# The products of the cached K pages with the query, on GpSimd as one multiply for a whole page

## The chip, the cores and the metric

The kernel runs on one core of one Trainium2 chip, as one program of five engines with their own instruction streams: TensorE (PE), VectorE (DVE), ScalarE (ACT), GpSimd (POOL) and SyncE (SP, which only issues DMAs here). The engines meet at semaphores that the kernel's author sets by hand. The metric is the device time of one execution in microseconds, as the median of the runs.

## The reference

One layer of a decoder, for a prompt of 256 tokens and for 8 sample sequences of one token each, with the same weights. What matters here is the sample sequences' block-sparse attention over their cached past: 1024 tokens in 8 pages of 128 tokens, 8 heads of 128.

```python
k_past = cache_k[l][page_table].reshape(DB, past_len, A_HEADS, A_DH)   # DB = 8 samples, past_len = 1024
...
ks = kbh[b_ix, h_ix, sel].astype(jnp.float32)
s_sel = jnp.einsum('bqhd,bhqsjd->bhqsj', qf, ks) * scale
```

For each sample, each past token and each head, the kernel needs the dot product of 128 elements of the key with 128 of the query. It computes them for all 8 pages (the block scores need all of them as well), 8 samples x 8 pages x 8 heads = 512 columns of 128 products. After them come block choice, softmax and the product with the V pages. Around this stand a SwiGLU, the combined input projection, retention, attention to a memory, three gated branch projections, the output projection and a second SwiGLU, all fp32.

## The kernel before

**Weights.** Each matrix is streamed in units of 128 x 8 x 256 fp32 (1 MB, 2048 elements a partition; half units of 0.5 MB have 1024). SP loads a unit into one of four buffers `raw`; ACT writes a rounded copy `splitH` (L502); DVE writes the rest, `splitL = raw - splitH` (L508, the "split"); PE multiplies with three matmuls for each 128x128 tile (L535 to L537).

**The gate loop.** The three gated branches are three rounds r = 0, 1, 2 of `split_gates`, each with 4 bodies of 2 steps c, so 8 steps. A step has four units: two full ones (columns of `w_gate`) and two half ones (the branch projection). The 8 samples' past is worked in beside them, a sample for each step: the K pages in round 0, the V pages in round 1. Round 2 has no pages. Between rounds 0 and 1 stands the softmax of the samples.

**The order on DVE in a step of round 0.** Half split, pages 0 and 1; half split, pages 2 and 3; full split of the next step's unit 0, pages 4 and 5; full split of the next step's unit 1, pages 6 and 7; the copy of the 64 score columns (L1329) and the gate product (L1298). A page (`dve_page`, L1314) is eight `tensor_tensor_reduce` of 128x128, one for each head: they multiply the page `kvA` by the query `qBA` (one row, broadcast by DMA to all partitions), leave the product in `kvA` and put the sum into a column of `Sb`. In the profile each is a CUSTOM_DVE and a short READ_ACCUMULATOR row.

**The pages.** `kvA` has four slots; page g is in slot g % 4. SP's order for each unit: wait until the split has freed the unit's raw buffer, load the next unit, then for two pages each wait until the slot is used (`kv_used`) and load it (`sp_page`, L451; its landing raises `page_full`). So SP, too, comes to a page's load only behind a split and behind the products four pages earlier.

**POOL.** Its stream is some memsets at the start, DMAs to and from scratch memory (L1450 to L1508), two all-reduces over partitions for the softmaxes (`pool_softmax`, L1182) and the reload of x (L1513). Between the last bias DMA (L1508) and the second all-reduce it has nothing to do.

Of the kernel before, what the change touches and what calls it, by code (L numbers as in the profile page):

```python
# [23 lines left out]
ALU = mybir.AluOpType  # L24
ACT = mybir.ActivationFunctionType
AX = mybir.AxisListType

P = 128
D_MODEL, SEQ, DEC, PAST, PAGE = 2048, 256, 8, 1024, 128
A_HEADS, A_DH, MOBA_BLOCK, MOBA_TOPK, T5_BUCKETS, T5_MAX_DIST = 8, 128, 256, 3, 32, 128  # L30
# [8 lines left out]
NPAGES = PAST // PAGE  # L39
# [56 lines left out]
def build(nc, d, o, sem, PS, block):  # L96
# [6 lines left out]
    def at(name, shape, offset, dt=F32):  # L103
        return nc.alloc_sbuf_tensor_at(name, [P, *shape], dt, offset=base + offset)
# [90 lines left out]
    kvA = at("kvA", [4, BR_W], A_MID)  # L195
    qBA = at("qBA", [2, BR_W], A_MID + 16384)
    pvSum = at("pvSum", [2, BR_W], A_MID + 16384)
    DEC_A = A_MID + 24576
    Sb = at("Sb", [2, NPAGES, A_HEADS], A_EV + 4 * ROWT)
# [75 lines left out]
    kv_used = [sem(f"kv_used{s}") for s in range(4)]  # L275
    page_full = [sem(f"page_full{s}") for s in range(4)]
    q_in = [sem(f"q_in{s}") for s in range(2)]
    qb_in = [sem(f"qb_in{s}") for s in range(2)]
    kq_ready = sem("kq_ready")
    gate_ps, sum_ps, d_sb, d_exp, d_max, d_maxall, d_logit = map(sem, (  # L280
# [89 lines left out]
    def wait_count(eng, s, n):  # L370

        if not (isinstance(n, int) and n <= 0):
            eng.wait_ge(s, n)
# [806 lines left out]
    def pool_softmax(pool, K):  # L1180
        pool.wait_ge(d_max, K.q + 1)
        nc.gpsimd.partition_all_reduce(K.t["mx"][:, :, :].rearrange("p b h -> p (b h)"),  # L1182
                                       K.t["mp"][:, :, :].rearrange("p b h -> p (b h)"), P,
                                       bass.bass_isa.ReduceOp.max).then_inc(d_maxall, 1)
# [129 lines left out]
    def dve_page(dve, i, c, g):  # L1314

        s = g % 4
        n0 = DKA.base // 4
        if g == 0:
            dve.wait_ge(q_in[c], i * 16 + 16)
            wait_count(dve, s_in_place, i * 2 + (c - 1))  # L1320
        dve.wait_ge(page_full[s], i * 64 + 16 * (2 * c + g // 4 + 1))
        for h in range(A_HEADS):
            k = kvA[:, s, h * P:(h + 1) * P]
            last = nc.vector.tensor_tensor_reduce(k, k, qBA[:, c, h * P:(h + 1) * P], 1.0, 0.0,  # L1324
                                                  ALU.mult, ALU.add, Sb[:, c, g, h:h + 1])
        last.then_inc(kv_used[s], 1)
        if g == NPAGES - 1:
            dve.wait_ge(kv_used[s], i * 4 + (n0 + 2 * c + 2))
            nc.vector.tensor_copy(DA["S"][:, bass.ds(i * 2 + c, 1), :, :], Sb[:, c:c + 1, :, :]  # L1329
                                  ).then_inc(s_in_place, 1)  # L1330

    def dve_value_page(dve, i, c, g):

        s = g % 4
        n0 = DKA.base // 4 + DEC * NPAGES // 4
        if g == 0:
            nc.vector.tensor_copy(Sb[:, c:c + 1, :, :], DA["L"][:, bass.ds(i * 2 + c, 1), :, :]
                                  ).then_inc(p_in_place, 1)
            dve.wait_ge(p_in_place, i * 2 + (c + 1))
        else:  # L1340
            before = DVE_PAGES[DVE_PAGES.index(g) - 1]
            dve.wait_ge(kv_used[before % 4], i * 4 + (n0 + 2 * c + before // 4 + 1))
        dve.wait_ge(page_full[s], i * 64 + 16 * (DEC * NPAGES // 4 + 2 * c + g // 4 + 1))
        if g == 0:
            last = nc.vector.tensor_tensor(
                pvSum[:, c, :].rearrange("p (h e) -> p h e", h=A_HEADS),
                kvA[:, s, :].rearrange("p (h e) -> p h e", h=A_HEADS),
                Sb[:, c, g, :].unsqueeze(2).to_broadcast([P, A_HEADS, P]), ALU.mult)
        else:
            for h in range(A_HEADS):  # L1350
                acc = pvSum[:, c, h * P:(h + 1) * P]
                last = nc.vector.scalar_tensor_tensor(acc, kvA[:, s, h * P:(h + 1) * P], Sb[:, c, g, h:h + 1],  # L1352
                                                      acc, ALU.mult, ALU.add)
        last.then_inc(kv_used[s], 1)
# [92 lines left out]
    @block.gpsimd  # L1447
    def _(pool):
        nc.gpsimd.memset(ones[:, :], 1.0).then_inc(ones_set, 1)
        pool.dma_start(ptab[0:1, :], d["page_table"]).then_inc(pt_in, 16)  # L1450
        pool.wait_ge(pt_in, 16)

        pool.wait_ge(turn_out, turns_until("mem_kv"))
        pool.dma_start(o["mem_k_prompt"].rearrange("(t p) c -> p t c", p=P), mkTok[:, :, :]).then_inc(stored, 16)
        pool.dma_start(o["mem_v_prompt"].rearrange("(t p) c -> p t c", p=P), mvTok0[:, :, :]).then_inc(stored, 16)
        pool.dma_start(scratch["mv"].rearrange("(t p) c -> p t c", p=P), mvTok0[:, :, :]).then_inc(kept, 16)
        pool.dma_start(scratch["mkT"], mkT0[:, :, :].rearrange("p a c -> p (a c)")).then_inc(kept, 16)
        pool.wait_ge(kept, 32)
        pool.wait_ge(stored, 32)

        pool.wait_ge(set_free[0], B_IN)
        pool.wait_ge(set_free[1], B_IN)
        pool.dma_start(scratch["x"], xT[:, :, :].rearrange("p a c -> p (a c)")).then_inc(x_kept, 16)

        pool.dma_start(cosT[:, :], d["cos"]).then_inc(rot_in, 16)
        pool.dma_start(sinT[:, :], d["sin"]).then_inc(rot_in, 16)
        pool.dma_start(kdecay[:, :, :], d["kdecay"]).then_inc(decay_in, 16)
        pool.dma_start(decay[:, :, :], d["decay"]).then_inc(decay_in, 16)
        pool.wait_ge(turn_out, turns_until("r"))
        pool.dma_start(scratch["vr"], vrS[0:DEC, :]).then_inc(kept, 16)  # L1470
        pool.wait_ge(kept, 48)
        for h in range(R_HEADS):
            pool.wait_ge(s_out, h + 1)
            pool.dma_start(o["ret_state_prompt"][h].rearrange("(t p) e -> p t e", p=P),
                           st[:, h % 2, :, :]).then_inc(st_sent[h % 2], 16)
        pool.wait_ge(st_sent[0], 32)
        pool.wait_ge(st_sent[1], 32)

        pool.wait_ge(r_all_done, 1)
        pool.dma_start(mkT[:, :, :].rearrange("p a c -> p (a c)"), scratch["mkT"]).then_inc(mk_in, 16)  # L1480
        pool.dma_start(mvTok[:, :, :], scratch["mv"].rearrange("(t p) c -> p t c", p=P)).then_inc(mk_in, 16)
        pool.wait_ge(turn_out, turns_until("m"))
        pool.dma_start(scratch["qm"], qmS[0:DEC, :]).then_inc(kept, 16)
        pool.wait_ge(kept, 64)
        pool_softmax(pool, DKM)

        pool.wait_ge(m_done, 1)
        pool.dma_start(t5w[0:T5_BUCKETS, :], d["t5_table"]).then_inc(t5_in, 16)
        pool.dma_start(bkp[0:T5_BUCKETS, :], d["bucket_prompt"]).then_inc(t5_in, 16)
        pool.dma_start(bkd[0:T5_BUCKETS, :], d["bucket_decode"]).then_inc(t5_in, 16)  # L1490
        pool.wait_ge(t5_ready, 1)
        pool.dma_start(scratch["t5"], t5row[0:A_HEADS, :].unsqueeze(1).to_broadcast([A_HEADS, P, 2 * SEQ])
                       ).then_inc(kept, 16)
        pool.wait_ge(kept, 80)
        pool.wait_ge(turn_out, turns_until("a"))
        pool.dma_start(o["v_prompt"].rearrange("(t p) c -> p t c", p=P), vaTok[:, :, :]).then_inc(stored, 16)
        pool.dma_start(o["k_prompt"].rearrange("(t p) c -> p t c", p=P), kaTok[:, :, :]).then_inc(stored, 16)
        pool.dma_start(o["k_sample"], rows[0:DEC, 0, :]).then_inc(stored, 16)
        pool.dma_start(o["v_sample"], rows[0:DEC, 1, :]).then_inc(stored, 16)
        pool.dma_start(scratch["qa"], rows[0:DEC, 2, :]).then_inc(kept, 16)  # L1500
        for h in range(A_HEADS):
            if h >= 2:
                pool.wait_ge(a_p, M_HEADS + h - 1)
            for it in range(2):

                diag = bass.AP(tensor=scratch["t5"].tensor, offset=h * P * 2 * SEQ + SEQ - 1 - it * P,
                               ap=[[2 * SEQ - 1, P], [1, SEQ]])
                pool.dma_start(bias[:, h % 2, it, :], diag).then_inc(bias_in[h % 2], 16)  # L1508
        pool.wait_ge(kept, 96)
        pool.wait_ge(stored, 96)  # L1510
        pool_softmax(pool, DKA)
        pool.wait_ge(merge_step, 8 + 3 * 8)
        pool.dma_start(xT[:, :, :].rearrange("p a c -> p (a c)"), scratch["x"]).then_inc(x_back, 16)  # L1513
        pool.wait_ge(x_back, 16)
# [275 lines left out]
```

## Time and profile before

| What | Value |
|---|---|
| Median of 3 runs | 3212.56 us (3212.06 to 3214.41) |
| Profiled execution, span from first to last instruction | 3206.6 us; no time of its own is given beside the span |
| PE, DVE, ACT, POOL busy over the span | 2874.9, 1581.3, 1079.9, 27.5 us |
| Round 0 of the gate loop (K pages) | 1722 to 1896 us |
| DMA over the span, in round 0 | 185 GB/s, 361 GB/s |

The profile is of one execution. A row's duration is from the start to the end of an instruction; on DVE the next one starts some 0.1 us before the end of the one in front of it, so the distance of starts is the better measure of a row of many. Shares of busy time are means over stages with different limits; what a stage is worth is read in the stage.

### The profile page before, as it was taken

The page shows a single profiled execution, that of the slowest core. Times are in us where ns is not written, and L with a number is a line of the kernel's source. Part 1 is how long each engine was busy: PE and PEld are TensorE (multiplying, and loading weights), DVE is VectorE, ACT ScalarE, POOL GpSimd, SP SyncE. Part 2 cuts the span into 40 slices and gives each one's busy share as a digit, 9 for nine tenths or more (in the row PEclk, how much of TensorE's full clock was granted, in tenths as well). Part 3 has the DMA queues.
Part 4 walks back from the last instruction along what each step waited for, and adds up shares of the span by engine and source line. Part 5 has one row for each costly group of instructions (what it writes and reads, how often), then busy time and mean ns, then how long its engine had stood idle before and what let it go on. Part 6 is the DMA issues. An engine that isn't in the chain of part 4 may idle for free. (4 is left out here: it accounts for less than half of the span.)

```text
span 3206.6 us, 53713 instructions
## 1 busy us (share of the span) xinstructions
PE 2874.9 (90%) x22369; PEld 2825.6 (88%) x22369; DVE 1581.3 (49%) x2708; ACT 1079.9 (34%) x846; POOL 27.5 (1%) x51
## 2 busy tenths in 40 slices
PE   6989999999988985988927859999979999999997
PEld 5989999999988975878916859999979999999996
DVE  3354444444455535351306988855444444444444
ACT  3434333333343332230313323323333433333333
POOL 0000000000000000000010000000000000000000
PEclk8999999999999995795969979989989999999999
DMA  4545555555564645565536978855635555555552
GB/s 163 188 163 180 175 183 183 182 175 181 167 187 145 183 135 184 193 226 170 171 64 237 364 254 295 294 184 183 198 118 178 178 182 184 180 174 183 184 155 82
DMA packets 499164, 593.69 MB, mean 185 GB/s; under 512 B 12104, under 2 KB 471112, under 8 KB 497760
## 3 DMA queue, kind: packets, MB, share of 16 engines
q1 hardware_dynamic: 485824, 564.44, 53.6%
q0 software_dynamic: 4912, 19.35, 2.1%
q10 hardware_dynamic: 8320, 8.39, 0.7%
q8 instruction: 76, 1.25, 0.2%
q14 instruction: 32, 0.26, 0.0%
HBM read 569.82 MB, written 22.32 MB: 185 GB/s over the span
## 5 line engine op out<-in xcount | busy, mean ns | idle before, releaser
L508 DVE TENSOR_TENSOR splitL<-raw,splitH 128x2048 fp32r<-128x2048 f32 x464 | 1011.5, 2182 | 1253.7 <-ACT splitH L502 1245.0
L535 PE MATMUL PS<-hH,splitH 128*128 128x264 f32 (+1 forms) x4864 | 1399.6, 288 | 85.5 <-DVE splitL L508 39.1
L502 ACT ACTIVATE splitH<-raw 128x2048 fp32r<-128x2048 f32 x464 | 845.7, 1828 | 1781.1 <-PE PS L537 1757.0
L536 PE MATMUL PS<-hL,splitH 128*128 128x264 f32 (+1 forms) x4864 | 1393.7, 287 | 0.0
L537 PE MATMUL PS<-hH,splitL 128*128 128x264 f32 (+1 forms) x4864 | 1392.5, 286 | 0.0
L535 PEld LDWEIGHTS PS<-hH,splitH 128*128 128x128 f32 x4864 | 933.5, 192 | 90.2 <-issue 60.8
L536 PEld LDWEIGHTS PS<-hL,splitH 128*128 128x128 f32 x4864 | 934.0, 192 | 0.0
L537 PEld LDWEIGHTS PS<-hH,splitL 128*128 128x128 f32 x4864 | 929.2, 191 | 0.0
L535 PE MATMUL PS<-hidH,splitH 128*128 128x264 f32 x1408 | 402.6, 286 | 7.3 <-DVE hidL L640 7.2
L536 PE MATMUL PS<-hidL,splitH 128*128 128x264 f32 x1408 | 399.9, 284 | 0.0
L537 PE MATMUL PS<-hidH,splitL 128*128 128x264 f32 x1408 | 399.4, 284 | 0.0
L535 PEld LDWEIGHTS PS<-hidH,splitH 128*128 128x128 f32 x1408 | 265.8, 189 | 11.3 <-issue 8.4
L536 PEld LDWEIGHTS PS<-hidL,splitH 128*128 128x128 f32 x1408 | 266.0, 189 | 0.0
L537 PEld LDWEIGHTS PS<-hidH,splitL 128*128 128x128 f32 x1408 | 264.8, 188 | 0.0
L1324 DVE CUSTOM_DVE_ANT_0 kvA<-kvA,qBA 128x128 f32<-128x128 f32 x512 | 111.3, 291 | 3.3 <-DMA kvA<-cache_k 3.3
L1352 DVE SCALAR_TENSOR_TENSOR pvSum<-kvA,Sb,pvSum 128x128 f32<-128x128 f32 x320 | 87.5, 348 | 1.1 <-DMA kvA<-cache_v 0.5
L535 PE MATMUL PS<-mgH,splitH 128*128 128x264 f32 x256 | 73.9, 289 | 6.4 <-DVE splitL L508 4.9
L536 PE MATMUL PS<-mgL,splitH 128*128 128x264 f32 x256 | 73.5, 287 | 0.0
L537 PE MATMUL PS<-mgH,splitL 128*128 128x264 f32 x256 | 73.4, 287 | 0.0
L909 PE MATMUL PS<-qrT,state 128*128 128x1 f32 x256 | 54.9, 352 | 19.2 <-DVE state L893 19.2
L909 PEld LDWEIGHTS PS<-qrT,state 128*128 128x128 f32 x256 | 54.8, 333 | 19.7 <-issue 15.4
L705 PE MATMUL PS<-EV,ones 128*128 128x264 f32 (+1 forms) x160 | 42.9, 434 | 19.5 <-ACT EV L688 19.5
(272 smaller groups left out, 1866.5 us busy)
## 6 DMA issues: line engine op xcount, KB each, us to landing
raw<-ffn_w SPq DMA_DIRECT2D x240, 1024.0 KB, 5.1
raw<-w_in SPq DMA_DIRECT2D x64, 1024.0 KB, 5.6
raw<-w_gate SPq DMA_DIRECT2D x48, 1024.0 KB, 5.6
kvA<-cache_k SPq DMA_DIRECT2D x64, 512.0 KB, 7.2
kvA<-cache_v SPq DMA_DIRECT2D x64, 512.0 KB, 5.8
raw<-ffn_w SPq DMA_DIRECT2D x32, 768.0 KB, 4.6
raw<-w_mem_kv SPq DMA_DIRECT2D x16, 1024.0 KB, 5.4
raw<-w_out SPq DMA_DIRECT2D x16, 1024.0 KB, 5.4
```

The source lines that it names most:

```text
L502: nc.scalar.activation(splitH[:, s, tiles, :], raw[:, u, 0:nk, :], ACT.Copy).then_inc(hi_ready, 1)
L508: nc.vector.tensor_tensor(splitL[:, s, tiles, :], raw[:, u, 0:nk, :], splitH[:, s, tiles, :].bitcast(F32), ALU.subtract).then_inc(split_re ...
L535: nc.tensor.matmul(out, w_hi, H[:, k, 0:n], start=first, stop=False)
L536: nc.tensor.matmul(out, w_hi, L[:, k, 0:n], start=False, stop=False)
L537: last = nc.tensor.matmul(out, w_lo, H[:, k, 0:n], start=False, stop=final)
L705: last = nc.tensor.matmul(PS[:, 7, 0:n], ones[:, :], EV[:, 4 * (r % 2) + k, 0:n], start=r == 0 and k == 0, stop=r == 3 and k == 3)
L909: last = nc.tensor.matmul(PS[:, p % 2, 2 * h + et:2 * h + et + 1], state[p][:, h, dt, et * P:(et + 1) * P], qrT[:, 2 * h + dt, bass.ds(i * ...
L1324: last = nc.vector.tensor_tensor_reduce(k, k, qBA[:, c, h * P:(h + 1) * P], 1.0, 0.0, ALU.mult, ALU.add, Sb[:, c, g, h:h + 1])
L1352: last = nc.vector.scalar_tensor_tensor(acc, kvA[:, s, h * P:(h + 1) * P], Sb[:, c, g, h:h + 1], acc, ALU.mult, ALU.add)
```

## The change

POOL gets a new loop, `pool_key_products`, placed in its stream behind the bias DMAs and in front of the second all-reduce. For each of the 64 pages it waits for the page (and for the query at a sample's first page) and multiplies the whole page by the broadcast query in one `tensor_tensor` of 128x1024, in place in `kvA`; each raises the new semaphore `key_prod`. DVE no longer waits for page and query, but for `key_prod`, and sums the page in one `tensor_reduce` over the 128 elements of each head into the 8 columns of `Sb`. The sum, as the products before, frees the slot.

```diff
--- before.py
+++ after.py
@@ -275,6 +275,7 @@
     kv_used = [sem(f"kv_used{s}") for s in range(4)]
     page_full = [sem(f"page_full{s}") for s in range(4)]
     q_in = [sem(f"q_in{s}") for s in range(2)]
+    key_prod = sem("key_prod")
     qb_in = [sem(f"qb_in{s}") for s in range(2)]
     kq_ready = sem("kq_ready")
     gate_ps, sum_ps, d_sb, d_exp, d_max, d_maxall, d_logit = map(sem, (
@@ -1316,18 +1317,23 @@
         s = g % 4
         n0 = DKA.base // 4
         if g == 0:
-            dve.wait_ge(q_in[c], i * 16 + 16)
             wait_count(dve, s_in_place, i * 2 + (c - 1))
-        dve.wait_ge(page_full[s], i * 64 + 16 * (2 * c + g // 4 + 1))
-        for h in range(A_HEADS):
-            k = kvA[:, s, h * P:(h + 1) * P]
-            last = nc.vector.tensor_tensor_reduce(k, k, qBA[:, c, h * P:(h + 1) * P], 1.0, 0.0,
-                                                  ALU.mult, ALU.add, Sb[:, c, g, h:h + 1])
-        last.then_inc(kv_used[s], 1)
+        dve.wait_ge(key_prod, i * 16 + (8 * c + g + 1))
+        nc.vector.tensor_reduce(Sb[:, c, g, :], kvA[:, s, :].rearrange("p (h e) -> p h e", h=A_HEADS),
+                                AX.X, ALU.add).then_inc(kv_used[s], 1)
         if g == NPAGES - 1:
             dve.wait_ge(kv_used[s], i * 4 + (n0 + 2 * c + 2))
             nc.vector.tensor_copy(DA["S"][:, bass.ds(i * 2 + c, 1), :, :], Sb[:, c:c + 1, :, :]
                                   ).then_inc(s_in_place, 1)
+
+    def pool_key_products(pool):
+
+        for b in range(DEC):
+            pool.wait_ge(q_in[b % 2], 16 * (b // 2 + 1))
+            for g in range(NPAGES):
+                pool.wait_ge(page_full[g % 4], 16 * (2 * b + g // 4 + 1))
+                nc.gpsimd.tensor_tensor(kvA[:, g % 4, :], kvA[:, g % 4, :], qBA[:, b % 2, :],
+                                        ALU.mult).then_inc(key_prod, 1)
 
     def dve_value_page(dve, i, c, g):
 
@@ -1508,6 +1514,7 @@
                 pool.dma_start(bias[:, h % 2, it, :], diag).then_inc(bias_in[h % 2], 16)
         pool.wait_ge(kept, 96)
         pool.wait_ge(stored, 96)
+        pool_key_products(pool)
         pool_softmax(pool, DKA)
         pool.wait_ge(merge_step, 8 + 3 * 8)
         pool.dma_start(xT[:, :, :].rearrange("p a c -> p (a c)"), scratch["x"]).then_inc(x_back, 16)
```

On POOL before, behind the bias DMAs (`bias<-scratch_t`), the second all-reduce follows at once (`A_mx<-A_mp`, the maximum of the samples' scores):

```order
L1508 DMA bias<-scratch_t 128x256 [waits a_p]
L1508 DMA bias<-scratch_t 128x256
L1182 ISA A_mx<-A_mp 128x64 [waits d_max,stored,kept]
L1513 DMA xT<-scratch_x 128x4224 [waits merge_step]
L1784 UNCONDITIONAL_BRANCH [waits x_back]
```

On POOL now, at the same place (a bare ISA row loads the code of the next kind of instruction; 64 multiplies in all):

```order
L1514 DMA bias<-scratch_t 128x256 [waits a_p]
L1335 ISA
L1335 TENSOR_TENSOR kvA<-kvA,qBA 128x1024 [waits q_in0,page_full0,stored,kept]
L1335 TENSOR_TENSOR kvA<-kvA,qBA 128x1024 [waits page_full1]
...
L1183 ISA
L1183 ISA A_mx<-A_mp 128x64 [waits d_max]
L1520 DMA xT<-scratch_x 128x4224 [waits merge_step]
```

The multiplies stand in POOL's gap, each behind the landing of its page, and a second load of code stands in front of the all-reduce.

On DVE before, the first two splits of round 0 and the pages behind them (a page is eight pairs of rows; the wait stands at its first):

```order
L508 TENSOR_TENSOR splitL<-raw,splitH 128x1024 [waits hi_ready,x_kept]
L1324 ISA kvA,Sb<-kvA,qBA 128x128 [waits page_full0,q_in0]
L1324 ISA Sb 128x1
...
L1324 ISA kvA,Sb<-kvA,qBA 128x128 [waits page_full1]
...
L508 TENSOR_TENSOR splitL<-raw,splitH 128x1024 [waits hi_ready]
L1324 ISA kvA,Sb<-kvA,qBA 128x128 [waits page_full2]
```

On DVE now, the whole first step:

```order
L509 TENSOR_TENSOR splitL<-raw,splitH 128x1024 [waits hi_ready,x_kept]
L1322 TENSOR_REDUCE Sb<-kvA 128x8 [waits key_prod] x2
L509 TENSOR_TENSOR splitL<-raw,splitH 128x1024 [waits hi_ready]
...
L509 TENSOR_TENSOR splitL<-raw,splitH 128x2048 [waits hi_ready]
L1322 TENSOR_REDUCE Sb<-kvA 128x8 [waits key_prod] x2
L1326 COPY A_S<-Sb 128x64 [waits kv_used3]
L1299 TENSOR_TENSOR accT<-EV,PS 128x528 [waits sig_ready]
```

The splits stand where they stood; 32 rows of products between two of them became two sums, each behind POOL instead of behind a DMA.

## Rows read from the trace of the kernel before

**Rows 1.** The profile's page: span, busy times, and DVE over 40 slices

```profile
span 3206.6 us, 53713 instructions
PE 2874.9 (90%) x22369; PEld 2825.6 (88%) x22369; DVE 1581.3 (49%) x2708; ACT 1079.9 (34%) x846; POOL 27.5 (1%) x51
...
DVE  3354444444455535351306988855444444444444
```

**Rows 2.** Windows, round 0: length, busy by engine (instructions), clock, DMA share, GB/s

```profile
core 0: us, PE busy (x) PEld busy (x) DVE busy (x) ACT busy (x) POOL busy (x), PEclk, DMA share, GB/s
...
1722.00:1896.00 174.00, 139.92 (x1094) 137.40 (x1092) 169.29 (x1072) 62.16 (x55) 0.00 (x0) 0.95 1.01 361
```

**Rows 3.** Timeline of DVE in round 0: start us, us, line, instruction

```profile
1722.30 1.23 DVE L508 TENSOR_TENSOR splitL<-raw,splitH 128x1024 fp32r<-128x1024 f32 x1 [9.89 <-ACT splitH L502]
1723.49 0.29 DVE L1324 CUSTOM_DVE_ANT_0 kvA<-kvA,qBA 128x128 f32<-128x128 f32 x1
...
1725.19 0.29 DVE L1324 CUSTOM_DVE_ANT_0 kvA<-kvA,qBA 128x128 f32<-128x128 f32 x1
...
1895.94 0.70 DVE L1298 TENSOR_TENSOR accT<-EV,PS 128x528 f32 x1
```

**Rows 4.** Chain of waits that ended last, in order of time: start us, us

```profile
1741.58 0.39 SPq L394
1742.15 8.50 DMA kvA<-cache_k
1750.68 0.29 DVE kvA L1324
...
1908.36 1.08 DVE A_mp L1145
```

**Rows 5.** Waits in 1712 to 1896: who waited for whom, us, times, longest

```profile
PE PS L535 <- DVE splitL L508: 22.3, 11, 3.2
...
DVE kvA L1324 <- DMA kvA<-cache_k: 3.3, 6, 1.0
```

**Rows 6.** Groups on DVE by shape: count, busy us, mean ns, idle before

```profile
L508 DVE TENSOR_TENSOR splitL<-raw,splitH 128x2048 fp32r<-128x2048 f32 x416 | 953.6, 2293 | 1225.1 <-ACT splitH L502 1216.3 <-DMA xT<-scratch_x 8.7
...
L508 DVE TENSOR_TENSOR splitL<-raw,splitH 128x1024 fp32r<-128x1024 f32 x48 | 57.9, 1221 | 28.6 <-ACT splitH L502 28.6
...
L1345 DVE TENSOR_TENSOR pvSum<-kvA,Sb 128x1024 f32<-128x1024 f32 x8 | 9.8, 1226 | 0.8
...
L998 DVE TENSOR_REDUCE MX<-sqb 128x1 f32<-128x256 f32 x16 | 6.2, 412 | 0.1
...
L998 DVE TENSOR_REDUCE MX<-sqb 128x1 f32<-128x128 f32 x8 | 2.3, 286 | 0.3
...
L1160 DVE TENSOR_REDUCE A_se<-A_L 128x64 f32<-128x512 f32 x1 | 1.1, 1068 | 0.8 <-ACT A_eo L1177 0.8
```

**Rows 7.** Timeline of POOL: two memsets, the last bias DMAs, the second all-reduce

```profile
0.23 0.10 POOL L1778 MEMSET const-float32-0.0<- 128x1 f32 x1 [0.23 <-issue]
...
0.71 0.20 POOL L1449 MEMSET ones<- 128x128 f32 x1 [0.29 <-POOLq L1778]
...
1698.51 1.06 POOL L1508 DMA_DIRECT2D bias<-scratch_t  x2 [2.63 <-DVE sqb L989]
1909.63 0.52 POOL L1182 PARTITION_ALL_REDUCE A_mx<-A_mp  x1 [210.06 <-DVE A_mp L1145]
```

**Rows 8.** DMA in 1712 to 1896: GB/s in 40 slices; landing of K pages

```profile
GB/s 135 357 375 389 372 334 372 383 355 330 361 357 380 352 374 328 370 368 341 381 376 372 391 336 371 378 386 350 352 327 361 364 369 361 380 362 383 330 279 371
...
kvA<-cache_k SPq DMA_DIRECT2D x64, 512.0 KB, 7.2
```

**Rows 9.** Timeline of PE behind an idle stretch

```profile
1777.83 0.39 PE L535 MATMUL PS<-hH,splitH 128*128 128x264 f32 x1 [2.69 <-DVE splitL L508]
...
1778.80 0.42 PE L535 MATMUL PS<-hH,splitH 128*128 128x264 f32 x1
...
1779.02 0.42 PE L536 MATMUL PS<-hL,splitH 128*128 128x264 f32 x1
```

## The prediction

> **What bounds the kernel now.** I read the page's totals and slices first [rows 1]. Over the whole span PE is the busy engine (90%) and VectorE (DVE) has slack (49%), but the slices show a short stretch in which DVE stands at eight and nine tenths. It holds the work that the change touches, so the averages say nothing about it.
>
> The table of windows [rows 2] puts edges on it: from 1722 to 1896 us, the eight samples' K pages, one step of the gate loop for each sample. In 174.0 us DVE is busy 169.3 us (97%), PE 139.9 us (80%), POOL nothing, and the DMA engines have a share of 1.01 at 361 GB/s. So two things are full at once, DVE and the DMA. From the first split at 1722.30 to the end of the last gate product at 1895.94 + 0.70 [rows 3] the stage lasts 174.3 us, 21.8 us a step.
>
> The chain of waits [rows 4] says which of the two ends last: it alternates between a page on its way (8.50 us at 1742.15) and DVE's own work (page products and splits). DVE waits for pages 3.3 us in all, PE for DVE's splits 22.3 us [rows 5]. DVE is the bound by a small margin, and the DMA engines are just behind it. That is the first thing that tells against a large gain: whatever DVE gives up, the DMA engines at a share of 1.00 do not.
>
> **The change, removed.** A page costs DVE eight products of 128x128 that start 0.21 us apart, 1723.49 to 1725.19 for one page [rows 3]: 1.70 us. There are 64 pages (eight for each of eight samples): 64 x 1.70 = 109 us of the stage's 174. The wait for the page and for the query's broadcast move with them to POOL.
>
> **Added on DVE.** One sum of 128x1024 into eight values for each page. The nearest rows are L998's sums over consecutive elements, 286 ns for 128 and 412 ns for 256 [rows 6]: 0.98 ns an element, so 286 + 896 x 0.98 = 1.17 us. The other end is L1160, 1068 ns for 512 elements (2.09 ns each, 2.1 us a page). It reads with a stride, the page does not; I take 1.17. DVE's step is then, by L508's two shapes [rows 6], 2 x 1.22 + 2 x 2.29 = 7.0 us of splits, 8 x 1.17 = 9.4 of sums, and 0.7 for the gate product [rows 3]: 17.1 instead of 21.8. Read alone this is a gain of 4.7 us a step.
>
> **Added on POOL.** 64 multiplies of 128x1024 in fp32. No row shows POOL computing on two operands; it does nothing but memsets, two all-reduces and DMA issues. Its memsets [rows 7] take 0.10 us for one element and 0.20 for 128, so one stream of elements goes at 0.83 ns each and 1024 take 0.95 us. A multiply has three streams. All beside each other: 0.95; the two reads one after the other and the write beside them: 0.1 + 2 x 0.85 = 1.8; all three in turn: 2.65. DVE does a product of this very shape in 1.23 us (L1345 [rows 6]). I take the middle of the last two memset figures, 2.2 us, since two reads and a write are what the instruction has to move, and keep 1.23 and 2.65 as ends. Eight of them are 17.6 us in a step of 21.8.
>
> The Trainium skill (GPSIMD Engine Reference, Performance versus the Vector engine) gives 4497 ns for a GpSimd add of two 128x2048 fp32 operands and 2293 ns for VectorE's. The trace agrees for VectorE (L508 at 128x2048, 2293 ns [rows 6]) and shows nothing for GpSimd; half of the first, 2.25 us as an estimate, would make the forecast below 3249.
>
> **Does a multiply run beside a split?** DVE's splits read two SBUF operands (raw and splitH), as the multiply does. No row shows POOL reading anything beside DVE, so both ends are open. Side by side, POOL's 17.6 us hide in the step. In turns, port time adds up: 8 x 2.2 + 7.0 = 24.6 us, and each of the four splits of a step costs a hand-over; the nearest row is A_mp's end at 1908.36 + 1.08 to POOL's A_mx at 1909.63 [rows 4, 7], 0.19 us. 24.6 + 4 x 0.19 = 25.4 us. The sums have one operand and I let them lie beside POOL's work. I take the turns, because a multiply and a split both want two operands at once and because the DVE order leaves POOL no window of its own: every split stands between two pairs of sums, each of which waits for POOL.
>
> The Trainium skill (SBUF — State Buffer, Who interferes with whom) says that VectorE and GpSimd share a pair of ports, that a VectorE instruction with two SBUF inputs and a GpSimd instruction that reads SBUF exclude each other for a whole instruction, and that a `tensor_reduce` does not take part. No run here shows it yet; by it the sum is the one in turns, without it the side-by-side one.
>
> **The waits.** DVE now waits on key_prod before each sum, and behind that wait stand the next split, and behind it PE and the SP queue (the next load into that raw buffer). A slot's round trip gets longer: SP's issue 0.6 (1742.15 - 1741.58 [rows 4]), the landing 7.2 [rows 8], and now multiply 2.2, sum 1.17 and two hand-overs 0.4 instead of a product of 1.70. That is 11.6 us for each half of a step, where a half now takes 10.9 and a half in turns 12.7. So it is covered in the turns case and costs up to 0.7 x 16 = 11 us side by side.
>
> **Ends of the stage.** The first multiply is in front of the first sum (2.2 + 0.2), and behind the last multiply stands one sum alone (1.17 + 0.2): 4 us once. POOL's two code switches (the bare ISA rows) cost nothing: the first falls into the time after the last bias DMA at 1698.51 + 1.06 [rows 7], 22 us before the first split; the second into the 12 us from the stage's end to A_mx [rows 3, 7]. Without that cover each would stand in the open, at a price that no row gives. POOL's later work (A_mx, x's reload) is behind the products but not late.
>
> **The sum.** (25.4 - 21.8) x 8 = 29, and 4: +33 us. The profiled span is 3206.6 us; the median of the runs is 3212.56, 6.0 us more, which lies around the span and stays. 3206.6 + 33 + 6.0 = 3245.6, so 3246.
>
> **Rivals.**
> - *Side by side* (0.22): POOL does not hold up the splits. Then the DMA share of 1.00 keeps the step at 21.8, and what is left is the 4 us at the ends and part of the 11 us of the round trip (7.2 us of landing hold some queueing that a longer step would take away). +4 to +15, 3221 as a value. For it: 17.6 us of POOL work fit into 21.8. Against: nothing in the trace.
> - *A longer multiply or sum* (0.15): multiply 2.65 in turns makes 8 x 2.65 + 7.0 + 0.8 = 29.0, +58 + 4: 3274. A sum of 2.1 us puts DVE alone at 7.0 + 16.8 + 0.7 = 24.5, so close to the ports' 25.4 that the two no longer hide each other; between 0 and 3 us a step, up to 3270.
> - *DVE's relief counts* (0.05), the faster side. Side by side, and the DMA engines take more: the busiest pieces of the stage move 391 GB/s in place of 361 [rows 8], so 174.3 x (1 - 361/391) = 13 us could go, 3200. It decides if a page comes back in under 10.9 us. The 4.7 us a step that DVE gives up are not to be had beyond that.
> - *PE's clock* (0.03): behind an idle 2.69 us at 1777.83 the matmuls start 0.22 us apart (1778.80, 1779.02), the 1.2 GHz level [rows 9]. A step has 144 matmuls (96 for two wide units, 48 for two half ones), 31.7 us at that pace. If longer waits held the low level, PE would bound the stage, up to 8 x (31.7 - 21.8) = 79: 3292. A busy PE gets the high level back in the rows (granted 0.92 to 1.00 here [rows 2]), so this is unlikely.
>
> **The numbers.** The turns case gets the rest, 0.55. This kernel's runs tell a difference from about 0.2%, 6.4 us. Faster takes the relief case and a little of side by side, 0.06; same takes half of side by side and a turns case with a multiply near 1.23 (8 x 1.23 + 7.0 + 0.8 = 17.6, under 21.8), 0.13; slower 0.81. The range goes from 3210, below which only the relief lies, to 3278, above which lie the clock and the sum at its worst added to a longer multiply. The turns case by itself has 3232 (multiply 2.0) to 3262 (2.45).
>
> **What the new profile would show.** POOL with 64 multiplies of about 2.2 us; DVE's sums at 1.17. In turns: splits that start late with PE and the SP queue behind them, splits or multiplies stretched by each other, a step of about 25 us, the DMA share down to some 0.87 and DVE's busy share down from 97%. Side by side: steps near 22 with the DMA share still 1.0, and DVE waiting for POOL or pages. I am wrong if the step is under 23 us, or if the V stage or the softmax between the stages moves, which this change leaves alone.

## The result and the profile after

The changed kernel takes 3248.68 us (median of 4 runs, 3248.51 to 3250.17), the kernel before 3213.05 us in the same comparison (3212.06 to 3214.41): a ratio of 1.0112, 95% interval 1.0098 to 1.0126. That is 35.6 us slower. The forecast was 3246, with a range of 3210 to 3278, and 33 us slower. In one later set a single execution of the kernel before took 4654 us at a granted clock of 0.57 in place of 0.93, and it is left out of all comparisons.

The page's totals and the DVE and POOL slices of the kernel after; they answer to [rows 1]:

```profile
span 3246.7 us, 52857 instructions
PE 2894.1 (89%) x22369; PEld 2839.9 (87%) x22369; DVE 1583.8 (49%) x1748; ACT 1079.7 (33%) x846; POOL 218.6 (7%) x115
...
DVE  3354444444455544351316887865444444444444
POOL 0000000000000000000016970000000000000000
```

DVE has 960 instructions fewer and is as busy as before (1583.8 and 1581.3 us). POOL has 64 instructions more and 191 us of work more, all in one stretch. The window of that stretch, round 0, with the columns of [rows 2]:

```profile
1725.00:1935.00 210.00, 153.63 (x1100) 148.63 (x1098) 172.28 (x112) 62.59 (x56) 190.94 (x64) 0.88 0.85 302
```

The edges of the stage and of its first step, on DVE:

```profile
1725.79 1.23 DVE L509 TENSOR_TENSOR splitL<-raw,splitH 128x1024 fp32r<-128x1024 f32 x1 [9.95 <-ACT splitH L503]
...
1753.09 0.69 DVE L1299 TENSOR_TENSOR accT<-EV,PS 128x528 f32<-128x528 f32 x1
...
1933.90 0.70 DVE L1299 TENSOR_TENSOR accT<-EV,PS 128x528 f32 x1
```

From the first split at 1725.79 to the end of the last gate product at 1933.90 + 0.70 the stage lasts 208.8 us in place of 174.3: 34.5 us, nearly the whole difference of the medians. An eighth of the stage is 26.1 us; the forecast had 25.4 for a step. DVE's share went from 97% to 82%, the DMA's from 1.01 to 0.85, so neither of the two bounds of before is one now; POOL is busy 91% of the stage. (The two profiles' spans differ by 40.1 us; 3.5 of it is that the stage starts later in this one execution, before any instruction that the change touches. By the 1.8 us that lie between span and time in the runs that have both, 3246.7 and 3248.51 here, the profiled execution of the kernel before took some 3208.4 us, less than any of its four timed ones.)

The groups by shape say what the instructions cost, POOL's multiply, then DVE's splits and sums; they answer to [rows 6]:

```profile
L1335 POOL TENSOR_TENSOR kvA<-kvA,qBA 128x1024 f32<-128x1024 f32 x64 | 190.9, 3012 | 38.8 <-DMA kvA<-cache_k 38.6
...
L509 DVE TENSOR_TENSOR splitL<-raw,splitH 128x2048 fp32r<-128x2048 f32 x416 | 972.0, 2337 | 1225.5 <-ACT splitH L503 1216.4 <-DMA xT<-scratch_x 9.1
...
L1322 DVE TENSOR_REDUCE Sb<-kvA 128x8 f32<-128x1024 f32 x64 | 77.0, 1212 | 35.6 <-POOL kvA L1335 35.6
L509 DVE TENSOR_TENSOR splitL<-raw,splitH 128x1024 fp32r<-128x1024 f32 x48 | 70.8, 1489 | 28.3 <-ACT splitH L503 28.3
```

A multiply takes 3.01 us on average. All rows of its line together give the spread:

```profile
L1335 POOL TENSOR_TENSOR kvA<-kvA,qBA x64: 2337/2405/4466, 1726.1 to 1927.9; 128x1024 f32<-128x1024 f32 x64
L1335 POOLq MODIFY_POOL_CONFIG  x2: 33/35/37, 1702.5 to 1702.5; - x2
```

The shortest is 2.34 us, the longest 4.47. And though only 32 of the 464 splits stand in round 0, the sums of all splits grew by 18.4 us (972.0 - 953.6) for the full and 12.9 us (70.8 - 57.9) for the half ones: about 1 us for each split of this stage. The timeline of one stretch of DVE, and of the POOL multiply at the same moment, shows how the two fit together:

```profile
1796.53 1.22 DVE L1322 TENSOR_REDUCE Sb<-kvA 128x8 f32<-128x1024 f32 x1 [1.14 <-POOL kvA L1335]
1797.66 3.31 DVE L509 TENSOR_TENSOR splitL<-raw,splitH 128x2048 fp32r<-128x2048 f32 x1
1800.90 1.21 DVE L1322 TENSOR_REDUCE Sb<-kvA 128x8 f32<-128x1024 f32 x1
1803.27 1.22 DVE L1322 TENSOR_REDUCE Sb<-kvA 128x8 f32<-128x1024 f32 x1 [1.16 <-POOL kvA L1335]
1804.64 1.01 DVE L1326 COPY A_S<-Sb 128x64 f32 x1
```

```profile
1798.78 4.46 POOL L1335 TENSOR_TENSOR kvA<-kvA,qBA 128x1024 f32<-128x1024 f32 x1
```

The split is issued at 1797.66, while POOL's earlier multiply still runs; that one ends at about 1798.78, when POOL's next instruction begins. From there the split needs its usual 2.2 us (to 1800.97). The multiply that begins at 1798.78 takes 4.46 us, which is 2.2 us of the split and 2.3 of its own. The waiting is inside the rows' durations and in no column for idle time. Read so, the stage's account is 64 x 2.34 = 150 us of multiplies and 16 x (1.22 + 2.29) = 56 us of splits: 206 of 208.8 us in turns. This is a little too much, since the rows overlap at their ends by up to 0.1 us. Counted without overlap, from the timelines of both engines, a multiply or a split is running in 24.9 to 25.1 us of each of the first six distances between two gate products, which are 25.6 to 26.3 us long; neither is in the remaining 0.6 to 1.2 us.

The chain of waits of one step, to be held against [rows 4] (the short pieces are left out):

```profile
1805.68 0.50 issue
1806.18 2.86 DVE splitL L509
1809.15 0.28 SPq L444
...
1811.15 4.24 DMA kvA<-cache_k
1815.47 13.50 POOL kvA L1335 x4
1828.99 1.23 DVE Sb L1322
```

This page landing takes 4.24 us, the one in the chain before took 8.50; what took its place is 13.5 us of four multiplies with two splits in them.

### The profile page after: what moved, and what is told of

Read it like the earlier page. It is cut to its first block, busy times and chain, and to the rows that moved or that the text cites. A ratio compares the mean times of both kernels' runs of the same rounds, so it can differ in the third digit from the quotient of the medians.

```text
span 3246.7 us, 52857 instructions
## 1 busy us (share of the span) xinstructions
PE 2894.1 (89%) x22369; PEld 2839.9 (87%) x22369; DVE 1583.8 (49%) x1748; ACT 1079.7 (33%) x846; POOL 218.6 (7%) x115
## 4 chain that ended last, share of the span: by engine, by line
PE 38%; POOL 4%; DMA 3%; DVE 3%; issue 1%; ACT 1%; SPq 0%; DVEq 0%; ACTq 0%; POOLq 0%
PE PS L536 12%; PE PS L537 12%; PE PS L538 12%; POOL kvA L1335 3%; DMA scratch_t<-t5row 1%; DMA kvA<-cache_k 1%; PE PS L604 1%; DVE splitL L509 1%; PE PS L706 1%; PE PS L615 1%; DVE Sb L1322 0%; PE PS L361 0%; ACT splitH L503 0%; DMA xT<-scratch_x 0%; DMA bias<-scratch_t 0%
## 5 line engine op out<-in xcount | busy, mean ns | idle before, releaser
L509 DVE TENSOR_TENSOR splitL<-raw,splitH 128x2048 fp32r<-128x2048 f32 x464 | 1042.8, 2249 | 1253.9 <-ACT splitH L503 1244.7
L1335 POOL TENSOR_TENSOR kvA<-kvA,qBA 128x1024 f32<-128x1024 f32 x64 | 190.9, 3012 | 38.8 <-DMA kvA<-cache_k 38.6
L1322 DVE TENSOR_REDUCE Sb<-kvA 128x8 f32<-128x1024 f32 x64 | 77.0, 1212 | 35.6 <-POOL kvA L1335 35.6
```

Source lines behind the costliest of these rows:

```text
L509: nc.vector.tensor_tensor(splitL[:, s, tiles, :], raw[:, u, 0:nk, :], splitH[:, s, tiles, :].bitcast(F32), ALU.subtract).then_inc(split_re ...
L1322: nc.vector.tensor_reduce(Sb[:, c, g, :], kvA[:, s, :].rearrange("p (h e) -> p h e", h=A_HEADS), AX.X, ALU.add).then_inc(kv_used[s], 1)
L1335: nc.gpsimd.tensor_tensor(kvA[:, g % 4, :], kvA[:, g % 4, :], qBA[:, b % 2, :], ALU.mult).then_inc(key_prod, 1)
```

## The experiments

All times are medians, all ratios against the kernel before in the same comparison. That kernel had 3212.67, 3213.65 and 3211.84 us in the three sets. A "step" is taken from one gate product to the next, as the mean of the seven distances between the eight (25.8 us in the changed kernel, 21.8 in the kernel before).

**POOL writes but does not read.** The multiply becomes three memsets of the page:

```diff
-                nc.gpsimd.tensor_tensor(kvA[:, g % 4, :], kvA[:, g % 4, :], qBA[:, b % 2, :],
-                                        ALU.mult).then_inc(key_prod, 1)
+                n = 2 * (8 * b + g)
+                nc.gpsimd.memset(kvA[:, g % 4, :], 0.5).then_inc(key_step, 1)
+                pool.wait_ge(key_step, n + 1)
+                nc.gpsimd.memset(kvA[:, g % 4, :], 0.25).then_inc(key_step, 1)
+                pool.wait_ge(key_step, n + 2)
+                nc.gpsimd.memset(kvA[:, g % 4, 0:BR_W // 2], 0.5).then_inc(key_prod, 1)
```

> The changed kernel, but POOL's multiply of a page is replaced by three memsets of the page one after the other (1024, 1024 and 512 elements), which write SBUF and read nothing; the products are left out. By the memsets of the trace before, this is 0.95 + 0.95 + 0.53 us and two hand-overs, some 2.7 us a page, longer than the multiply takes by itself (2.34 us). Theory of turns (a multiply and a split exclude each other since both read two SBUF operands): the splits go back to 1.22 and 2.29 us, the step is bounded by POOL's own 8 x 2.7 = 21.6 us or the DMA's 21.8, so 22 to 23.5 us, and the time is 3214 to 3230 us. Rival (POOL is simply too slow, and hand-overs between POOL and DVE cost the rest): a POOL that takes longer gives a step of 26 us or more and 3249 us or more, and splits as long as in the changed kernel.

3228.86 us, ratio 1.0051 (1.0035 to 1.0068). The groups of POOL and of the splits:

```profile
L1336 POOL MEMSET kvA<- 128x1024 f32 x64 | 61.0, 953 | 50.3 <-DMA kvA<-cache_k 50.1
L1338 POOL MEMSET kvA<- 128x1024 f32 x64 | 61.0, 953 | 3.7
L1340 POOL MEMSET kvA<- 128x512 f32 x64 | 33.6, 525 | 3.7
```

```profile
L509 DVE TENSOR_TENSOR splitL<-raw,splitH 128x2048 fp32r<-128x2048 f32 x416 | 953.5, 2293 | 1225.1 <-ACT splitH L503 1216.1 <-DMA xT<-scratch_x 8.9
...
L509 DVE TENSOR_TENSOR splitL<-raw,splitH 128x1024 fp32r<-128x1024 f32 x48 | 57.9, 1220 | 31.0 <-ACT splitH L503 31.0
```

A page takes POOL 2.50 us (1724.02 to 1726.52 from one page's first memset to the next's), more than a multiply by itself. Still the kernel is 20 us faster than the changed one, and the splits are exactly those of [rows 6]. So it is not POOL's length that stretches them, and not its writing. 16 us of the loss stay; the step is 23.9 us, more than the 22 to 23.5 expected. The chain of this run shows what holds it: a split, 2 us of SP, a page that takes 8.73 us to land (1793.48) and the memsets of four pages, which is the loop taken up below.

**Splits with one operand.** In round 0 the split becomes a sum over groups of one element of `raw`:

```diff
+    def dve_split_one(dve, B, c, u, nk=UK, gate=False):
...
+            nc.vector.tensor_reduce(splitL[:, s, tiles, :], raw[:, u, 0:nk, :].unsqueeze(3),
+                                    AX.X, ALU.add).then_inc(split_ready, 1)
...
-                    split(eng, b, cc, u, nk, True)
+                    (split if on_act or r else dve_split_one)(eng, b, cc, u, nk, True)
```

> The changed kernel, but the split of round 0 reads one operand: a sum over groups of one element of raw (same length, same place, same waits), so the subtraction of splitH is left out there. POOL still multiplies whole pages. Theory of turns: the exclusion is gone, multiplies fall from a mean of 3.01 us to about 2.34 each and splits are not stretched; the step goes from 26.1 us to 21.8 to 23.2 (the DMA's bound, or two round trips of a slot at 11.6), the time to 3214 to 3228 us. Rival (the multiply's length and the waits for it make the step): no change, 3249 us.

> Control: the kernel before with the same one-operand splits in round 0 (the subtraction of splitH is left out there). If the sum over groups of one element takes what the subtraction takes (1.22 and 2.29 us), the time stays at 3213 us within 6 us by either theory. If it takes another time, this run gives the size of that.

The control is the kernel before: 3213.56 us, 1.0001 (0.9992 to 1.0011), so this form costs what the subtraction costs. In the changed kernel it gives 3225.57 us (3217.54 to 3232.64), 1.0046 (1.0029 to 1.0063). The profile is of the fastest of its four executions, with a step of 22.8 us. The multiplies and the round's splits there:

```profile
L1343 POOL TENSOR_TENSOR kvA<-kvA,qBA 128x1024 f32<-128x1024 f32 x64 | 150.9, 2387 | 51.7 <-DMA kvA<-cache_k 51.7
```

```profile
L517 DVE TENSOR_REDUCE splitL<-raw 128x2048 fp32r<-128x2048 f32 x16 | 36.4, 2276 | 0.0
L517 DVE TENSOR_REDUCE splitL<-raw 128x1024 fp32r<-128x1024 f32 x16 | 19.4, 1214 | 12.6 <-ACT splitH L503 12.6
```

The multiply's mean is 2.39 us now, and all 64 lie between 2.35 and 2.42; nothing is stretched. Together the two runs say what this exclusion needs: a POOL instruction that reads, and a split with two SBUF operands. Taking either away is worth 20 and 23 us of the 36.

**What DVE's relief is worth.** The sums stay, POOL does nothing, and DVE waits for the page itself:

```diff
-        dve.wait_ge(key_prod, i * 16 + (8 * c + g + 1))
+        if g == 0:
+            dve.wait_ge(q_in[c], i * 16 + 16)
+        dve.wait_ge(page_full[s], i * 64 + 16 * (2 * c + g // 4 + 1))
...
-        pool_key_products(pool)
```

> The DVE side of the change alone: DVE waits for the landed page and sums it, POOL does nothing, and the products with the query are left out. DVE's step falls from 21.8 to about 17.4 us. Theory that the DMA engines stand right behind DVE (share 1.01 before): the step falls only to 20.2 to 21.8 us, so 3200 to 3213 us. Rival, that DVE's relief counts: 8 x 4.4 = 35 us, 3178 us.

3203.28 us, 0.9968 (0.9956 to 0.9981): 9 us, where DVE alone would have given 35. Its window:

```profile
1725.00:1889.00 164.00, 139.15 (x1097) 137.47 (x1095) 135.59 (x112) 62.50 (x56) 0.00 (x0) 0.95 1.05 379
```

DVE is busy 83%, and the DMA engines at a share of 1.05 and 379 GB/s are what is left; the next run puts this to the test.

**The same with half of each page loaded** from the third sample on (the first body of SP's loop is written out for it):

```diff
+        w = BR_W if values or isinstance(i4, int) and i4 == 0 else BR_W // 2
-        sp.dma_start(kvA[:, s, :], ...
+        sp.dma_start(kvA[:, s, 0:w], ...
```

> The kernel in which DVE only sums the landed pages and POOL does nothing, with half of each K page (512 of 1024 columns) loaded from the third sample on; products and half the keys are left out. Theory that the DMA engines set its step of 20.6 us: data per step fall from 7.86 to 5.77 MB, 16.0 us at 361 GB/s, and DVE's own 17.4 us or PE (144 matmuls 0.12 us apart, 17.3) bounds: six steps of about 17.6 to 18.5 us, 3184 to 3192 us. Rival (the waits between engines set it): no change, 3203 us.

3188.66 us, 0.9922 (0.9902 to 0.9942), as the DMA theory said (3184 to 3192). The bound behind DVE in this stage was the DMA.

**Two of eight pages on POOL.** Pages 3 and 7 of each sample; for the others DVE does its eight products as before:

```diff
+POOL_PAGES = (3, 7)
...
-            for g in range(NPAGES):
+            for g in POOL_PAGES:
```

> The changed kernel with POOL multiplying only pages 3 and 7 of each sample; the other six stay on DVE as eight products each, as before. Theory of turns: DVE's products read two SBUF operands too (page and query), so POOL's multiplies exclude them as well as the splits. Port time of a step is 7.0 us of splits, 6 x 1.70 of products and 2 x 2.34 of multiplies, 21.9 us, with the 2.4 us of sums only partly beside them: a step of 22 to 23 us, 3214 to 3224 us, no gain. Rival (DVE's work on two pages is simply moved away): DVE's step is 7.0 + 10.2 + 2.4 + 0.7 = 20.3 us, the DMA's bound is what is left (20.6 us in the run with sums only), so 3203 to 3208 us.

3239.27 us, 1.0081 (1.006 to 1.0101). Both theories missed: a quarter of the pages costs 26 us, most of what all of them cost. The multiplies are as long as ever, and a DVE product beside one shows why:

```profile
L1347 POOL TENSOR_TENSOR kvA<-kvA,qBA 128x1024 f32<-128x1024 f32 x16 | 48.1, 3005 | 165.2 <-DMA kvA<-cache_k 165.2
```

```profile
1791.03 2.29 DVE L510 TENSOR_TENSOR splitL<-raw,splitH 128x2048 fp32r<-128x2048 f32 x1
1793.23 2.48 DVE L1333 CUSTOM_DVE_ANT_0 kvA<-kvA,qBA 128x128 f32<-128x128 f32 x1
1795.64 0.28 DVE L1333 CUSTOM_DVE_ANT_0 kvA<-kvA,qBA 128x128 f32<-128x128 f32 x1
```

```profile
1791.55 4.01 POOL L1347 TENSOR_TENSOR kvA<-kvA,qBA 128x1024 f32<-128x1024 f32 x1 [8.60 <-DMA kvA<-cache_k]
```

The multiply starts at 1791.55 and stands until the split is over (1793.32); then DVE's product stands until the multiply is over (1795.56). A product that takes 0.28 us takes 2.48 there. The sum of 21.9 us, and the 22 to 23 expected from it, took the sums to lie at least partly beside a multiply. They don't: DVE comes to a page's sum only when that page's multiply is over, and its splits and products, nearly all else that it does in the step, have two operands in SBUF. In series, with 0.9 for the copy and the gate product, it is 7.0 + 10.2 + 4.7 + 2.4 + 0.9 = 25.2 us; the step is 24.6 (1847.90 to 1872.51, for one).

**What else is in the loss: the loop through SP.** With one-operand splits 13 us were left by the medians, and in the profiled execution, the fastest, POOL stood 28 us behind pages (51.7 less the 23.6 ahead of the first). Two runs look for the cause. In the first, half pages again:

> The changed kernel with the one-operand splits in round 0 and half of each K page loaded from the third sample on (subtraction and half the keys left out). Theory that without the exclusion the pages' round trip through load, multiply and sum is what is left of the loss: landings get shorter, POOL's own 8 x 2.36 = 18.9 us bounds, six steps of 19 to 20.5 us, 3203 to 3212 us. Rival (hand-overs between POOL and DVE are what is left): no change, 3222 to 3228 us.

3214.36 us, 1.0002 (0.9992 to 1.0012): a gain, but a smaller one than the 3203 to 3212 expected, though the DMA engines now have room (a share of 0.75 to 0.84). Its chain shows the reason:

```profile
1816.77 9.47 POOL kvA L1345 x4
...
1827.39 2.29 DVE splitL L519
...
1831.16 0.38 SPq L395
...
1831.80 8.25 DMA kvA<-cache_k
```

Half a page takes 8.25 us to land. SP issues the 1 MB weight unit (L395) straight ahead of it, and it comes to both only when the split has freed the unit's buffer. To see whether the order is the cause, the pages were issued ahead of the weight unit in round 0:

```diff
-                        sp_gate_load(sp, nr, ni, n_c, u)
+                        if r == 1:
+                            sp_gate_load(sp, nr, ni, n_c, u)
                         sp_page(sp, r, pages[0], i4, c, 2 * u)
                         sp_page(sp, r, pages[1], i4, c, 2 * u + 1)
+                        if r == 0:
+                            sp_gate_load(sp, nr, ni, n_c, u)
```

> The changed kernel with the one-operand splits in round 0 (subtraction left out), and in round 0 SP issues a unit's two K pages ahead of the unit's weight load instead of behind it. In the run with one-operand splits alone, the chain of a step is a split, SP 2 us, a page's landing of 7 to 9.5 us behind the 1 MB weight load issued just ahead of it, and four multiplies of 9.4 us. Theory that this loop through SP is what is left of the loss without the exclusion: landings fall by up to 2.9 us (1 MB at 361 GB/s), the DMA's 21.8 us bounds again, 3212 to 3220 us. Rival (the rest is hand-overs or PE's clock): no change, 3222 to 3228 us.

3207.29 us, 0.9986 (0.9977 to 0.9995), more than expected. The page landings in the chain of the stage fell from 5.7 to 9.6 us with the weights first to 5.3 to 6.7 us, and the window shows the DMA engines full again:

```profile
1725.00:1900.00 175.00, 139.62 (x1090) 135.82 (x1088) 147.02 (x140) 61.38 (x54) 147.71 (x63) 0.93 1.02 367
```

With full pages, without the exclusion and with the pages first, POOL's multiplies cost nothing at all; the step is 20.8 us.

**Is it this loop that sets the changed kernel's step?** Its chain adds up to a step just as well. Half pages, and pages first, in the changed kernel itself:

> The changed kernel with half of each K page loaded from the third sample on (half the keys left out). Theory of turns: port time, 8 x 2.34 + 7.0 = 25.7 us, sets the step of the changed kernel and the pages' round trip is covered, so lighter loads change next to nothing: steps of 25.5 to 26.1 us, 3244 to 3250 us. Rival (pages come late and set the step): six steps fall by 2 to 3 us, 3230 to 3237 us.

> The changed kernel with the pages issued ahead of the unit's weight load in round 0; nothing is left out. Theory of turns: port time (8 x 2.34 + 7.0 = 25.7 us) sets the step, and the loop through SP, whose chain adds up to the same 26 us, is stretched by the port and not the other way round: steps of 25.5 to 26 us, 3242 to 3249 us. Rival (the loop through SP sets the step): landings of 4.6 us get shorter by up to 2.9 us and the steps with them, 3226 to 3235 us.

3243.60 us, 1.0091 (1.007 to 1.0112), and 3241.00 us, 1.0089 (1.0073 to 1.0104). Steps of 25.3 and 25.2 us: 0.5 and 0.6 us less than 25.8, not 2 to 3. Both times lie just under what the theory of turns allowed (3244 and 3242), and so do both steps (25.5). By itself pages first is a weak test, since the landings in its chain are hardly shorter (4.46 us at 1830.30, where the changed kernel has 4.59 at 1836.87). The count without overlap settles it: a multiply or a split is running in 24.9 to 25.0 us of each of the first six distances in both runs, as it is in 24.9 to 25.1 in the changed kernel. What shrank is the time in which neither runs and POOL waits for a page, from 0.6 to 1.2 us a step to 0.6 at most from the third sample on with half pages, and throughout with pages first. The turns set 25.0 us of the step, and the loop adds up to 1.2.

**Pages first in the kernel before.** Nothing is left out here:

> The kernel before with the pages issued ahead of the unit's weight load in round 0; nothing is left out. DVE waited 3.3 us for pages there; these may go, the DMA's share of 1.01 stays: 3208 to 3214 us. If weights come late instead (they are issued up to two pages' products later, 3.4 us), 3214 to 3225 us.

3211.22 us, 0.9996 (0.9987 to 1.0005): no change. In round 0 DVE is busy 169.4 of 171 us (99%) and the DMA's share is 1.03, so both bounds stand as they did, and no run that computes everything beat the kernel before.

## Why the prediction was right

- **The bound.** DVE with the DMA just behind it: shown by the sums-only run, 9 us of gain for 35 us of DVE's time, and by half pages.
- **The sum.** The multiply was put at 2.2 us and is 2.34; the DVE sum at 1.17 and is 1.21. The turns were put at 24.6 us a step and take 25.0. Hand-overs were put at 0.76 us a step; the time in which neither engine's instruction runs is 0.6 to 1.2 us, but it is POOL's wait for a page in the loop through SP, and half pages and pages first shorten it. That the size of this term fits is luck. Fill and drain had 4 us: the first step is 27.9 us long (1725.79 to 1753.71), some 2 us more than the others, so this was too much and hides part of what the steps had too little. In all +33 forecast, +35.6 measured. The 6.0 us between span and median are not time around the span, which is 1.8 us; the rest is that the profiled execution was a fast one. The sum comes to the same, since it starts from the median again.
- **The turns.** Chosen over side by side by argument, without a row; the two one-sided runs show that the choice was right, and that for split and multiply it hangs on what POOL reads and on the split's second operand. It is not the whole rule, since the copy, which has one operand, was held up as well. The Trainium skill's rule (SBUF — State Buffer, Who interferes with whom) is what these runs show, as far as they go: a split waited for a multiply's end, a sum never did (1.20 to 1.22 us in all 64).
- **Side by side.** Priced at +4 to +15; the run without the exclusion has +13. The place was wrong: the prediction had a round trip of 11.6 us for each half step, by a slot. The runs show a loop once a step, by the raw buffer: split, SP, a page behind 1 MB of weights, four multiplies. Putting the pages first took its cost away.
- **DVE's relief.** At most 13 us were granted; 9 came with POOL idle, 5 with POOL at work and nothing in its way.
- **PE's clock.** The mean granted clock in round 0 went from 0.95 to 0.88, PE's busy time from 139.9 to 153.6 us, still 73% of the stage; PE is not the bound. The rows that the prediction goes by (0.92 to 1.00) are seven windows of 22 us; the eighth had 0.79.
- **What was to be seen.** DMA share 0.85 (forecast 0.87), a step of about 25 us, splits and multiplies that stretch each other: all there. The V pages' round did not move: in 202 us from the softmax's end on DVE is busy 163.1 us, before 163.2, and PE 197.0 and 197.1. POOL's first code switch lies at 1702.5, 23 us ahead of the first split, the second at 1932.5, 15 us ahead of the all-reduce at 1947.5; neither holds anything up. (From the stage's end to the all-reduce it was 13 us before, not 12.)

What stays open is what the step would be if POOL never waited for a page; the nearest to it are single distances of 24.9 and 25.0 us in the runs with half pages and with pages first.

## What to carry to other kernels

Before work goes from DVE to POOL, list what DVE does beside it. In these runs DVE's two-operand instructions on SBUF and POOL's multiplies took turns, so their times added up; of the one-operand work the sum was not held up and the copy was. Look also for the bound just behind the one that is relieved (here a DMA share of 1.01), since it caps the gain whatever the new engine does. A stretched duration with no idle time in front of it is a wait that the profile keeps inside the instruction: compare the minimum and the mean of a group.

## What was not expected

- The copy of 64 columns (L1326, one operand) takes 1.01 to 1.14 us in seven of the eight steps and 0.20 in the last one, where no multiply runs; it was 0.20 in all eight before. So a one-operand instruction can wait too. Why the copy does and the sum doesn't, no run here tells apart.
- DVE's products with a running sum wait like a split, up to 2.50 us for one of 0.28.
- A sum over groups of one element runs at the subtraction's speed, 2.28 us for 2048 elements.
- The two engines alternate. In the changed kernel no split and no multiply was longer than 4.47 us, which is about one multiply (2.34) and one full split (2.29): neither waited for more than one of the other.
